# Attention units taken in pairs: scores of two, then values of the two before

### Which function is being tuned?

```python
def fox_attend(q, k, v, c_q, c_k, pos_q, pos_k):
    s = jnp.einsum('bqhd,bkhd->bhqk', q, k).astype(jnp.float32) * (HEAD_DIM ** -0.5)
    s = s + jnp.swapaxes(c_q, 1, 2)[..., :, None] - jnp.swapaxes(c_k, 1, 2)[..., None, :]
    s = jnp.where(pos_k[None, :] <= pos_q[:, None], s, -jnp.inf)
    p = jax.nn.softmax(s, axis=-1)
    return jnp.einsum('bhqk,bkhd->bqhd', p.astype(v.dtype), v)
...
    def step(h, inp):                       # the scan, per chunk
        ...
        y = jnp.einsum('btsgr,bsgrp->btgrp', m, xc)
        y = y + jnp.einsum('btgn,bgrpn->btgrp', cc, h) * jnp.exp(cum)[..., None]
        ...
        h_new = h * jnp.exp(last)[..., None, None] + jnp.einsum('bsgr,bsgrp,bsgn->bgrpn', w_s, xc, bc)
        return h_new, y
```

### What does the change do?

Units are grouped in pairs inside a head, (0,1), (2,3), (4,5), (6,7) and (8) alone. TensorE takes the scores of both units of a pair, then the values of both units of the pair in front, instead of one and one with a distance of three. The max-pass products, before one in front of a unit's values and one behind, come in twos at pairs 4 and 6. A scan step whose number falls on either unit of a pair now comes after the whole pair. ScalarE takes the exponentials of both units, then its copy of the last head's values and sums, then its steps. VectorE's program is untouched.

```diff
-LAG = 3
+PAIRS = [[h * HU + u for u in (at, at + 1) if u < HU] for h in range(FH) for at in range(0, HU, 2)]
+PAIR_CHUNKS = {2: ((), (0,)), 4: ((1, 2), (3, 4)), 6: ((5, 6), (7, 8))}
 CHUNKS_AT = {3: ((), (0,)), 4: ((1,), (2,)), 5: ((3,), (4,)), 6: ((5,), (6,)), 7: ((7,), (8,))}
 MAX_AT = 8
...
-        for n in range(NUNITS):
-            h = n // HU
-            before, behind = CHUNKS_AT.get(n % HU, ((), ())) if h + 1 < FH else ((), ())
-            if h and n % HU == 0:
-                values(n - LAG)
-            scores(n)
+        for g, pair in enumerate(PAIRS):
+            h, at = pair[0] // HU, pair[0] % HU
+            before, behind = PAIR_CHUNKS.get(at, ((), ())) if h + 1 < FH else ((), ())
+            if h and at == 0:
+                for n in PAIRS[g - 1]:
+                    values(n)
+            for n in pair:
+                scores(n)
             for m in before:
                 chunk(h + 1, m)
-            if n >= LAG and n % HU:
-                values(n - LAG)
+            if g and at:
+                for n in PAIRS[g - 1]:
+                    values(n)
             for m in behind:
                 chunk(h + 1, m)
-            if h + 1 < FH and n % HU == MAX_AT:
+            if h + 1 < FH and at == MAX_AT:
                 maximum(h + 1)
-            if n in SCAN_AT:
-                step, c = SCAN_AT[n]
-                scan_steps[step](c)
-        for n in range(NUNITS - LAG, NUNITS):
+            for n in pair:
+                if n in SCAN_AT:
+                    step, c = SCAN_AT[n]
+                    scan_steps[step](c)
+        for n in PAIRS[-1]:
             values(n)
...
-        for n in range(NUNITS):
-            copied = n // HU - 1 if n % HU == LAG else -1
-            if 0 <= copied < FH - 3:
-                copy_values(copied)
-            exps(n)
-            if copied >= FH - 3:
-                copy_values(copied)
-            if n % HU == MAX_AT and n // HU + 1 < FH:
-                max_rows(n // HU + 1)
-            if n in SCAN_AT:
-                step, c = SCAN_AT[n]
-                scan_steps[step](c)
-            for batch in M_HIGH_AT.get(n, ()):
-                m_high(batch)
+        for pair in PAIRS:
+            for n in pair:
+                exps(n)
+            if pair[0] and pair[0] % HU == 0:
+                copy_values(pair[0] // HU - 1)
+            if pair[0] % HU == MAX_AT and pair[0] // HU + 1 < FH:
+                max_rows(pair[0] // HU + 1)
+            for n in pair:
+                if n in SCAN_AT:
+                    step, c = SCAN_AT[n]
+                    scan_steps[step](c)
+                for batch in M_HIGH_AT.get(n, ()):
+                    m_high(batch)
```

### What does the profiler show before the change?

The page is one execution under the profiler, slowest core; times in us unless marked ns, Lnnn a source line. Parts: engine busy times, 40 slices in busy tenths (PEclk is TensorE's granted clock), DMA queues, the critical chain, the costliest instruction groups (busy, mean ns, idle before and its releaser), DMA issues.

```text
span 735.6 us, 12381 instructions; the slowest of 8 cores (724.7 to 735.6 us)
## 1 busy us (share of the span) xinstructions
PE 693.4 (94%) x5075; PEld 667.0 (91%) x5075; DVE 468.2 (64%) x944; ACT 272.9 (37%) x438; POOL 32.7 (4%) x55
## 2 busy tenths in 40 slices
PE   3799999999999999999899999899799999999994
PEld 3799999999999999998788888789699999999993
DVE  6768676757666872465676887585845555664435
ACT  4454151514151515243343334344543344333320
POOL 1100000000000000020210000000000000000003
PEclk9999999999999999999999999999799999999997
DMA  8862222222223112317777646855156555445401
GB/s 211 221 200 65 65 80 65 83 62 72 62 68 109 29 48 71 102 46 210 159 135 152 136 97 120 227 184 172 61 172 230 182 189 200 175 172 172 173 1 59
DMA packets 67576, 92.64 MB, mean 126 GB/s; under 512 B 34400, under 2 KB 57208, under 8 KB 61632
## 3 DMA queue, kind: packets, MB, share of 16 engines
q1 hardware_dynamic: 65248, 84.69, 40.8%
q10 hardware_dynamic: 2272, 7.16, 3.4%
HBM read 76.72 MB, written 13.15 MB: 122 GB/s over the span
## 4 chain that ended last, share of the span: by engine, by line
PE 80%; DVE 8%; DMA 4%; SPq 3%; ACT 3%; issue 2%; POOL 0%; POOLq 0%; ACTq 0%; DVEq 0%
PE psum L853 21%; PE psum L854 21%; PE psum L855 21%; PE psum L1018 5%; SPq L535 2%; DMA w_raw<-in_w_ch 2%; PE psum L934 2%; DMA wv_raw<-in_w_tok 2%; PE psum L822 2%; PE psum L999 1%; PE psum L1000 1%; PE psum L900 1%; PE psum L917 1%; DMA kB<-c_lo_rows 1%; DVE cv L1629 1%
## 5 line engine op out<-in xcount | busy, mean ns | idle before, releaser
L1979 DVE TENSOR_TENSOR s_lo<-s_raw,s_hi 128x2048 fp32r<-128x2048 f32 x37 | 84.8, 2292 | 73.6 <-ACT s_hi L1486 73.4
L1486 ACT ACTIVATE s_hi<-s_raw 128x2048 fp32r<-128x2048 f32 x35 | 67.0, 1915 | 113.8 <-PE psum L855 113.8
L853 PE MATMUL psum<-h_hi,s_hi 128*128 128x264 f32 x352 | 101.2, 287 | 0.0
L854 PE MATMUL psum<-h_lo,s_hi 128*128 128x264 f32 x352 | 101.0, 287 | 0.0
L855 PE MATMUL psum<-h_hi,s_lo 128*128 128x264 f32 x352 | 100.5, 286 | 0.0
L853 PE MATMUL psum<-hT_hi,wx_hi 128*128 128x256 f32 (+1 forms) x320 | 94.6, 296 | 0.4 <-DVE wx_lo L1594 0.3
L854 PE MATMUL psum<-hT_lo,wx_hi 128*128 128x256 f32 (+1 forms) x320 | 92.8, 290 | 0.0
L855 PE MATMUL psum<-hT_hi,wx_lo 128*128 128x256 f32 (+1 forms) x320 | 92.7, 290 | 0.0
L853 PE MATMUL psum<-hT_hi,wk_hi 128*128 128x256 f32 (+2 forms) x248 | 74.3, 300 | 1.6 <-DVE wk_lo L1594 1.6
L855 PE MATMUL psum<-hT_hi,wk_lo 128*128 128x256 f32 (+2 forms) x248 | 72.5, 292 | 0.0
L854 PE MATMUL psum<-hT_lo,wk_hi 128*128 128x256 f32 (+2 forms) x248 | 72.5, 292 | 0.0
(11 more groups left out here) (289 smaller groups left out, 1540.5 us busy)
## 6 DMA issues: line engine op xcount, KB each, us to landing
s_raw<-in_w_stream SPq DMA_DIRECT2D x37, 1024.0 KB, 5.0
xb<-in_x_win ACTq DMA_DIRECT2D x13, 512.0 KB, 3.9
w_raw<-in_w_ch SPq DMA_DIRECT2D x10, 512.0 KB, 4.1
kB<-k_hi_ch SPq DMA_DIRECT2D x6, 592.0 KB
kA<-k_hi_ch SPq DMA_DIRECT2D x6, 592.0 KB, 8.1
kA<-k_lo_ch SPq DMA_DIRECT2D x6, 592.0 KB, 10.5
v_heads<-v_stage SPq DMA_DIRECT2D x16, 192.0 KB, 2.3
k_hi_ch<-kst_hi SPq DMA_DIRECT2D x8, 384.0 KB, 2.6
```

Of the source, the lines that this page charges most:

```text
L853: pe.matmul(out, lhs[0], rhs[0], start=first, stop=False)
L854: pe.matmul(out, lhs[0], rhs[1], start=False, stop=False)
L1486: a.activation(s_hi[u % HR][:, :, :], s_raw[u % RR][:, :, :], ACT.Copy).then_inc(s_hi_done, 1)
L1979: v.tensor_tensor(s_lo[u % HR][:, :, :], s_raw[u % RR][:, :, :], raw_view(s_hi[u % HR][:, :, :]), ALU.subtract).then_inc(s_lo_done, 1)
```

### How long did it take before?

| what | value |
|---|---|
| median of 3 executions | 734.55 us (734.15 to 804.15) |
| the profiled execution's own time | 737.39 us |
| its span on the slowest core (core 1) | 735.6 us |
| spans of all cores | 724.7 to 735.6 us |
| TensorE matmul busy | 693.4 us (94%) |
| VectorE busy | 468.2 us (64%) |
| ScalarE busy | 272.9 us (37%) |
| attention stage, 372 to 490 us: TensorE / VectorE / ScalarE busy | 110.84 / 88.23 / 45.32 us |
| granted TensorE clock, 383 to 403 us and 461 to 481 us | 0.91 |

### Did it help?

The kernel now needs 1.1% more time.

The changed kernel took 744.72 us (median of 6, 736.91 to 748.19) against 734.99 us before: a ratio of 1.0113, 95% interval 1.0077 to 1.0149. It is slower by 1.1%, some 8.3 us by this ratio (the two medians are 9.7 us apart).

What follows compares the result with a forecast made beforehand. The prediction took TensorE as the limit, busy 110.8 of 118 us in the attention stage and still the limit after it. 734.5 us less 2.2 us (returns) and 0.8 us (transposes) gave 731.5 us, range 728.5 to 735.0 us.

Steps and rivals of the forecast that it cites:

- The gain that was counted: Attention stage, TensorE: four fewer returns a head at 0.18 us, 4.3 us in all, 2.2 us credited in heads 0, 4, 5.
- The second term: One more value unit between the last max-pass product and the maximum's transposes hides 0.1 to 0.4 us a head, some 0.8 us.
- in heads 1 to 3 VectorE sets the pace, and I credit them with nothing: Heads with scan steps: VectorE's reduction gates the third max-pass product; new waits take the 2.2 us, so no gain is credited.
- The named way to the other side: Heads 1 to 3: max-pass products in twos plus later scan products stall TensorE 2 us more each; 737 us, no separate chance.
- max-pass products in twos on two banks: Follow-up rival, attention stage: this placement makes TensorE's waits, near 4.6 us even with scan steps back, time near 744 us.
- blocks of four value products: Follow-up rival: four fp32 value products together lower the clock or slow TensorE anywhere; half the loss stays, 738 to 740 us.

### Why was the prediction wrong?

The prediction was 731.5 us (728.5 to 735.0), a gain of 3 us; the kernel took 744.72 us against 734.99 us, ratio 1.0113 (1.0077 to 1.0149).

**The main cause.** The pairing put the scan's state products (those whose result VectorE adds to the scan's state) later on TensorE, behind the scores of one more unit, two units' values and the first max-pass product (these find the next head's row maximum, and VectorE reduces each), while VectorE's queue stayed as it was. VectorE has 2.9 us of scan additions and pooling between the end of the state products and its first reduction of a max-pass product; TensorE had 3.1 us of other work there before, and has 1.4 us now. So it waits for a bank of the max pass to be reduced, 2.3 us in head 1, 1.5 us in head 2 and 0.8 us in head 3, and behind such a wait its granted clock often falls to 0.50 (1.2 GHz) for some 3 or 7 us. The median core's attention stage went from 111.2 to 117.1 us. With the scan steps put back in place and the pairs kept, the kernel took 737.61 us against 738.29 us of before on the same chip (ratio 0.9999, 0.9976 to 1.0021). With the steps made late in the old order, without any pair, the longest of four undisturbed cores went from 730.6 to 745.0 us. Of the steps it is the state products: put back alone, they left 732.2 us against 730.6 us on those cores, where the whole change went from 733.3 to 742.65 us on another chip.

**The gain that was counted does not exist.** The step was: each return from fp32 value products to faster ones costs 0.18 us, and 24 returns fewer give 4.3 us, of which 2.2 us, in the three heads without scan steps, were credited. The 0.18 us was read from two distances between starts, 0.43 us behind values against 0.24 us ahead of them. It is no price of the return but a part of what the fp32 products take, which the records show on the product behind them. A block of six value products with an fp32 product behind it takes 2.69 us, 0.45 us each, and a single unit's two take 0.68 + 0.18 = 0.86 us, no more. A pair of units comes every 2.70 us after, a unit every 1.35 us before. With pairs in the heads without scan steps alone the kernel took 737.83 us against 738.29 us, ratio 1.0003 (0.9974 to 1.0032).

The second term, 0.8 us from one more value unit ahead of the transposes of the maximum, was about 0.4 us: on every core of the profile before, the transposes began 0.2 us late in heads 0 and 4 and not at all late in heads 1 to 3, and after the change in none.

**The wait was seen, its price was not.** The step "in heads 1 to 3 VectorE sets the pace, and I credit them with nothing" had the mechanism right: the late state products and the gated third max-pass product are what the trace shows. But it let the new waits use up a gain that was not there. Without that, the new order is a loss even where the clock holds: on core 7 of the first profile of the changed kernel the stage took 113.2 us instead of 111.0, 2.2 us more. The waits that the profile lists explain 0.9 us of it (4.9 against 4.0 us in the stage); the rest lies in shorter gaps and distances and was not traced.

**The clock and the transfers were left out.** Over two profiles of the changed kernel all 16 cores waited 2.3 us in head 1, and on 12 of them a stretch at 0.50 followed. With the steps back in place the wait was 1.3 us, and none of 8 cores fell. The length of the longest wait does not decide it alone: in the old order, with 0.6 us and then 1.0 us in head 1, 3 of 8 cores fell before the change and 4 of 8 in the kernel with pairs in other heads. What one fall costs shows before the change, where head 1 took 24.4 us with it and 22.9 us without. In the first profile of the changed kernel two cores with falls alone took 115.1 and 115.2 us for the stage, against 113.2 us for the one without. The five cores with 117.1 us and more all waited 0.7 to 2.4 us for a late transfer of queries, and four of them had a fall of some 7 us instead of some 3. So the median core's 5.9 us are some 2.2 us of the new order, and the rest is falls of the clock and late transfers, which no run takes apart. The named way to the other side (2 us more of stalls in each of three heads, 737 us) had the late scan products right; but the waits for reductions grew by 1.5 us over the three heads, not by 6, and these terms were missing. The Trainium skill, TensorE: Matmul & The Clock Gate, section "What's actually happening", has half clock as the default state, which activity must lift; the trace agrees: on core 0 the fall comes in an empty 2 us, and the clock is back at 1.00 after some 6 us of full work.

**The slowest of eight.** The falls differ between cores and executions, and the metric takes the worst core. With pairs and late steps most cores have them, and a core that meets a late transfer of queries (waits of 1.5 and 2.5 us; there was one of 2.5 us before the change too) ends last: 739.8 us on the longest core of one profile, where the shortest had 729.3 us. Added up over eight cores, these waits were 3.5 us before, 7.8 and 11.4 us with the change, and none with the scan steps in place. A single profiled execution showed none of the loss: spans of 735.6 before and 735.1 us after.

**The rivals.** That max-pass products in twos on two banks make the waits is refuted: laid singly, with the steps still late, the same wait was 2.26 us and the kernel took 747.67 us against 738.29 us. Why that variant is even slower than the change (by some 3 us) was not settled; its waits for late queries add up to 16.9 us. That blocks of four value products are slow in themselves is refuted by the 737.83 us with pairs in three heads.

### What carries over to other kernels?

When one engine's order is changed, move the other engines' queues in thought with it: compare, between a hand-over and the next thing that comes back, the work that each engine has in between (here 2.9 us on VectorE against 3.1 us, then 1.4 us, on TensorE). Take the cost of a product from a long block of equal ones and never from the distance to a neighbour of another kind. Price a wait of TensorE of about 2 us in a full stage at more than its length, for the clock behind it (12 of 16 cores fell here). Where a product waits for several transfers at once, look for one that it does not read: here the first max-pass product waits for `qB`, up to 2.8 us, and never uses it; taking `qB` out of that wait was not tried. Judge a kernel on eight cores by the stage lengths of all of them.

### What did the runs show of the hardware?

The start of a fast product behind an fp32 one is recorded while the record of the fp32 one still runs, and its distance to the next start is 0.30 us instead of 0.12 us. A wait of 2.3 us was followed by half clock on 12 of 16 cores, and with the same kernel the other four kept theirs; two waits of 0.6 and 1.0 us close together were followed by it on 7 of 16 cores, one of 1.3 us on none of 16. Where a slow stretch met further waits it went on, over 16 us on one core. A product that waited for a transfer began 0.09 us behind its landing. On a chip whose one half was held at 0.94 on average in all executions, the other half was not touched by it: the longest of cores 0 to 3 took 730.6 us (median of 7) while the whole kernel took 753.35 us.
